# Two-bank score and index spans in the large attention tiles, and a reordered seam before the last attention

### What is the reference?

```
# iq, ik, iw: indexer queries, keys, weights; aq, ak, av: attention queries, keys, values
logits = relu(einsum('bqhd,bld->bqhl', iq, ik))
index  = einsum('bqhl,bqh->bql', logits, iw)           # masked by chunk
sel    = top_k(index, topk)                            # topk = 256
s      = einsum('bqkgd,bqnkd->bqkgn', aq, ak[sel]) * hd ** -0.5
o      = einsum('bqkgn,bqnkd->bqkgd', softmax(s), av[sel])
```

### Which lines change?

1. `wide(t)` holds for tiles 4 to 7 (640 to 1024 keys). There a score or an index product of a head is one span over two neighbouring PSUM banks: PE still writes it in two pieces, one per bank, and signals once, after the second; ACT (ReLU) and DVE (index sum, score pass) read the span with one instruction each. `take` hands out an even pair of banks and records who had them before. Index steps of these tiles take turns among six banks instead of seven, and their warm-up products use the bank of the next turn-back.
2. The seam: after tile 7's last score DVE completes tile 8's search, splits tile 8's queries, writes the bias, and only then normalises tile 7's attention, into `xin` instead of `probs[0]`; the wait of attend(8) for the store is gone.
3. Products placed between heads are moved: of the 24 products of the first retention projection (rq0) 16 stay in attend(7), at heads 1, 2, 4 and 6, and 8 come at the seam, after turn_back(7); the rq projections of tiles 5 to 7 are spread over heads 2 to 6 instead of 1 to 6, that of tile 8 over heads 2 to 5 instead of 1 to 4; both transposes of cached indexer keys come after head 2 of attend(6).

```
+def wide(t):
+    return BW < keys_of(t) <= 2 * BW
+def first_piece(n):
+    return -(-n // (2 * DEC)) * DEC
+def pieces_of(a, b):
+    return [(a, b)] if b - a <= BW else [(a, a + first_piece(b - a)), (a + first_piece(b - a), b)]
 def chunks_of(t):
     n = keys_of(t)
+    if wide(t):
+        return [(0, n)]
...
+FIRST_HERE = {1: (0, 4), 2: (4, 8), 4: (8, 12), 6: (12, 16)}
-SAMPLE_RQ = {1: (0, 2), 2: (2, 4), 3: (4, 6), 4: (6, 8)}
+SAMPLE_RQ = {2: (0, 2), 3: (2, 4), 4: (4, 6), 5: (6, 8)}
+AHEAD_PARTS = {2: (0, 5), 3: (5, 10), 4: (10, 15), 5: (15, 20), 6: (20, PRODUCTS)}
...
+        def ao_of(t):
+            return xin[:, 0:BW] if t == NT - 1 else probs[0][:, 0:BW]
...
-        bank = [ctx.enter_context(nc.psum_tensor(f"bank{b}", [P, BW], F32)) for b in range(NB)]
+        banks = ctx.enter_context(nc.psum_tensor("banks", [P, NB * BW], F32))
+        bank = [banks[:, b * BW:(b + 1) * BW] for b in range(NB)]
...
+        def take(key, b=None, among=NB - 1, pair=False):
             if b is None:
+                turn[0] += pair and turn[0] % among % 2
                 b = turn[0] % among
+                turn[0] += 1 + pair
+            covers = range(b, b + 1 + pair)
             use[key] = (b, uses[b])
+            before[key] = sorted({last_user[x] for x in covers if last_user[x]})
+            for x in covers:
+                last_user[x] = (b, uses[b])
             uses[b] += 1
...
+        def span(key, n):
+            if n <= BW:
+                return of(key)[:, 0:n]
+            start = (bank_use(key)[0] + 1) * BW - first_piece(n)
+            return banks[:, start:start + n]
...
             def index(t):
                 if 2 <= t < SAMPLE:
-                    keep_busy(("index", *index_steps(t)[0], t))
+                    keep_busy(("back", t - 2) if wide(t) else ("index", *index_steps(t)[0], t))
...
                     if kind == "score":
                         a, b = chunks_of(t)[n]
                         wait_free(pe, key)
-                        out = of(key)[:, 0:b - a]
-                        pe.matmul(out, aqT[:, h, :], kT_hi[:, kv, a:b], start=True, stop=False)
-                        pe.matmul(out, aqT[:, h, :], kT_lo[:, kv, a:b], start=False, stop=True).then_inc(*fills(key))
+                        for i, j in pieces_of(a, b):
+                            out = span(key, b - a)[:, i - a:j - a]
+                            pe.matmul(out, aqT[:, h, :], kT_hi[:, kv, i:j], start=True, stop=False)
+                            mm = pe.matmul(out, aqT[:, h, :], kT_lo[:, kv, i:j], start=False, stop=True)
+                        mm.then_inc(*fills(key))
...
             turn_back(NT - 1)
+            project_r("q", 0, False, (16, PRODUCTS))
             attend(SAMPLE)
...
-                if t:
+                if 0 < t < SAMPLE:
                     dve.wait_ge(ao_stored, 16 * t)
...
                 dve.wait_ge(ao_step, t + 1)
-                if t not in (NT - 2, SAMPLE):
+                if t == NT - 1:
+                    complete(SAMPLE, 8)
+                    lo_queries("turn_aq", SAMPLE, aqT)
+                    wait_drained(dve, last_score(t, heads - 1))
+                    choose(SAMPLE)
+                elif t not in (NT - 2, SAMPLE):
                     finish_choice(t + 1)
```

More of the change, by code:

```diff
@@ L95 @@
 BETWEEN_HEADS = {1: "kv", 5: "turn"}
+PRODUCTS = 3 * KD
 AHEAD_RQ = 5
 FIRST_RQ = {1: (0, 4), 2: (4, 8), 3: (8, 12), 4: (12, 16), 5: (16, 20), 6: (20, 24)}
-SAMPLE_RQ = {1: (0, 2), 2: (2, 4), 3: (4, 6), 4: (6, 8)}
+FIRST_HERE = {1: (0, 4), 2: (4, 8), 4: (8, 12), 6: (12, 16)}
+SAMPLE_RQ = {2: (0, 2), 3: (2, 4), 4: (4, 6), 5: (6, 8)}
+AHEAD_PARTS = {2: (0, 5), 3: (5, 10), 4: (10, 15), 5: (15, 20), 6: (20, PRODUCTS)}
 def ahead_parts(t):
-    return SAMPLE_RQ if t == SAMPLE else FIRST_RQ
-CACHED = {(NT - 2, 2): ("ci", 0), (NT - 2, 3): ("ci", 1), (NT - 1, 5): ("ck", 0), (NT - 1, 7): ("ck", 1)}
+    return SAMPLE_RQ if t == SAMPLE else AHEAD_PARTS
+CACHED = {(NT - 2, 2): ("ci", (0, 1)), (NT - 1, 5): ("ck", 0), (NT - 1, 7): ("ck", 1)}
 RETAINED = {(SAMPLE, 1): [("rk", 0)], (SAMPLE, 2): [("rk", 1)], (SAMPLE, 3): [("angles", 0)]}
@@ L145, in attention_order @@
             order.append(("between", "rq", (t + 2, ahead_parts(t + 2)[h])))
-        if t == NT - 1 and h in FIRST_RQ:
-            order.append(("between", "rq0", FIRST_RQ[h]))
+        if t == NT - 1 and h in FIRST_HERE:
+            order.append(("between", "rq0", FIRST_HERE[h]))
         if (t, h) in CACHED:
-            order.append(("between", *CACHED[t, h]))
+            name, which = CACHED[t, h]
+            order += [("between", name, n) for n in (which if name == "ci" else (which,))]
         if (t, h) in RETAINED:
@@ L196, in copy_order @@
     return order + [item[0] for item in held]
-PRODUCTS = 3 * KD
 AHEAD = {0: PRODUCTS, 1: PRODUCTS // 2}
@@ L419, in hybrid_stream_step @@
         rden = sb("rden", [P, AH])
-        ao = probs[0][:, 0:BW]
+        def ao_of(t):
+            return xin[:, 0:BW] if t == NT - 1 else probs[0][:, 0:BW]
         def idx_of(t):
@@ L535, in hybrid_stream_step @@
         use = {}
+        before = {}
+        last_user = [None] * NB
         turn = [0]
-        def take(key, b=None, among=NB - 1):
+        def take(key, b=None, among=NB - 1, pair=False):
             if b is None:
+                turn[0] += pair and turn[0] % among % 2
                 b = turn[0] % among
-                turn[0] += 1
+                turn[0] += 1 + pair
+            covers = range(b, b + 1 + pair)
             use[key] = (b, uses[b])
+            before[key] = sorted({last_user[x] for x in covers if last_user[x]})
+            for x in covers:
+                last_user[x] = (b, uses[b])
             uses[b] += 1
@@ L561, in take_attention @@
                 elif step[0] == "between" and step[1] not in ("weights", "rk", "angles", "aq", "rq0"):
-                    take((step[1], "A", step[2]), among=among)
+                    own = step[1] == "iq" and among == NB - 2
+                    take((step[1], "A", step[2]), NB - 2 if own else None, among)
                 elif step[0] in ("score", "turn"):
-                    take((*step, t), among=among)
+                    take((*step, t), among=among, pair=step[0] == "score" and wide(t))
             take(("attended", t), NB - 1)
@@ L572, in take_rows, with take_x @@
             take_turned(t)
-        def take_x(t):
+        def take_x(t, among=NB - 1):
             for half in range(2):
-                take((f"x{half}", "A", t))
+                take((f"x{half}", "A", t), among=among)
         take_x(0)
@@ L581, in hybrid_stream_step @@
             take(("aq", "A", t), NB - 1)
+            among = NB - 2 if wide(t) else NB - 1
             for kind, *step in index_order(t):
                 if kind == "index":
-                    take(("index", *step, t))
+                    take(("index", *step, t), among=among, pair=wide(t))
                 elif kind == "x":
-                    take_x(step[0])
+                    take_x(step[0], among)
                 elif kind == "fold":
@@ L592, in hybrid_stream_step @@
                 take_rows(1)
-            take(("turn_aq", "A", t), among=NB - 3 if t == SAMPLE else NB - 1)
+            among = NB - 3 if t == SAMPLE else NB - 2 if wide(t) else NB - 1
+            take(("turn_aq", "A", t), among=among)
             if t:
-                take(("back", t - 1), among=NB - 3 if t == SAMPLE else NB - 1)
+                take(("back", t - 1), among=among)
         take_attention(SAMPLE)
@@ L623, in wait_free @@
         def wait_free(eng, key):
+            if isinstance(key[-1], int) and key in use:
+                for b, n in before[key]:
+                    eng.wait_ge(drained[b], n + 1)
+                return
             b, n = bank_use(key)
@@ L878, in store_attended_sample @@
                         sp.dma_start(rows.rearrange("t (j a d) -> t j a d", a=2, d=HD)[:, :, a, :],
-                                     ao[a * DEC:(a + 1) * DEC, 0:AH // 2 * HD].rearrange("p (j d) -> p j d", d=HD))\
+                                     ao_of(SAMPLE)[a * DEC:(a + 1) * DEC, 0:AH // 2 * HD].rearrange("p (j d) -> p j d", d=HD))\
                           .then_inc(ao_sample_stored, 16)
@@ L1100, in index @@
                     wait_free(pe, key)
-                    out = of(key)[:, 0:b - a]
-                    pe.matmul(out, iqT[:, h, :], kiT_hi[:, a:b], start=True, stop=False)
-                    pe.matmul(out, iqT[:, h, :], kiT_lo[:, a:b], start=False, stop=True).then_inc(*fills(key))
+                    for i, j in pieces_of(a, b):
+                        out = span(key, b - a)[:, i - a:j - a]
+                        pe.matmul(out, iqT[:, h, :], kiT_hi[:, i:j], start=True, stop=False)
+                        mm = pe.matmul(out, iqT[:, h, :], kiT_lo[:, i:j], start=False, stop=True)
+                    mm.then_inc(*fills(key))
             def project_r(name, t, first=False, part=(0, PRODUCTS), begins="q"):
```

(15 more changed lines are left out.)

### What does the profiler show before the change?

How to read it: one execution, slowest core, us unless ns; L and a number is a source line. 1 busy time by engine, 2 the same in 40 slices (tenths; PEclk the granted TensorE clock), 3 DMA queues, 4 the chain that set the end, 5 groups by cost and what they waited for, 6 DMA issues and landing times.

```text
span 813.3 us, 12475 instructions
## 1 busy us (share of the span) xinstructions
PE 743.2 (91%) x4200; PEld 610.7 (75%) x4200; DVE 490.1 (60%) x1188; ACT 339.7 (42%) x771; POOL 168.1 (21%) x361
## 2 busy tenths in 40 slices
PE   5899988899999999987789999999989999999993
PEld 4677867677877877866677788888777788888882
DVE  6553787987777887879857433445755433333244
ACT  6655565746566576664654211111435111000120
POOL 1333324131222202220022222222230111100111
PEclk9998999999999999999979999999999999999997
DMA  9630312021202003041337422222666432233431
GB/s 289 227 111 24 103 35 85 24 71 35 78 23 91 10 26 79 18 131 27 93 110 211 139 72 71 84 98 84 213 215 207 160 127 83 91 107 108 129 104 39
DMA packets 38002, 81.93 MB, mean 101 GB/s; under 512 B 13825, under 2 KB 14993, under 8 KB 36673
## 3 DMA queue, kind: packets, MB, share of 16 engines
q1 hardware_dynamic: 31104, 61.91, 24.2%
q0 software_dynamic: 6416, 19.31, 7.4%
q10 hardware_dynamic: 432, 0.09, 0.1%
HBM read 59.71 MB, written 21.58 MB: 100 GB/s over the span
## 4 chain that ended last, share of the span: by engine, by line
PE 65%; DVE 14%; ACT 7%; issue 6%; DMA 6%; POOL 1%; DVEq 0%; SPq 0%; ACTq 0%; POOLq 0%
PE bank L997 45%; PE bank L1180 3%; PE bank L1017 3%; PE bank L1193 3%; DMA xT<-turned_x 2%; DVE probs L1933 2%; PE bank L1031 2%; DVE w_lo L1659 2%; DMA stage<-in_w_out 2%; PE bank L1102 2%; PE bank L1103 1%; DVE work L1765 1%; DVE idx L1746 1%; ACT w_hi L1338 1%; PE bank L1172 1%
## 5 line engine op out<-in xcount | busy, mean ns | idle before, releaser
L997 PE MATMUL bank<-w_hi,xT 128*128 128x512 f32 (+1 forms) x1040 | 334.6, 390 | 5.4 <-DVE xT L1692 2.6
L997 PEld LDWEIGHTS bank<-w_hi,xT 128*128 128x128 f32 x1040 | 193.2, 189 | 45.8 <-DMA xT<-turned_x 3.7
L997 PE MATMUL bank<-w_lo,xT 128*128 128x512 f32 (+1 forms) x520 | 199.9, 384 | 0.0
L997 PEld LDWEIGHTS bank<-w_lo,xT 128*128 128x128 f32 x520 | 98.4, 189 | 16.6
L997 PE MATMUL bank<-w_hi,mT 128*128 128x512 f32 x256 | 83.1, 397 | 1.2 <-DVE w_lo L1659 1.1
L1448 ACT ACTIVATE probs<-probs,low 128x128 f32<-128x128 f32 (+7 forms) x60 | 47.8, 801 | 40.4 <-DVE low L1933 40.4
L997 PEld LDWEIGHTS bank<-w_hi,mT 128*128 128x128 f32 x256 | 48.0, 188 | 14.2 <-DVE w_lo L1659 3.0
L1509 ACT ACTIVATE bank<-bank 128x384 f32<-128x384 f32 (+5 forms) x108 | 48.5, 476 | 21.6 <-PE bank L1103 21.1
L1180 PE MATMUL bank<-ident,probs 128*128 128x128 f32 (+1 forms) x284 | 44.5, 286 | 13.7 <-ACT probs L1448 13.4
L1343 ACT CAST mT<-bank 128x512 fp32r<-128x512 f32 x16 | 8.6, 588 | 105.0 <-PE bank L1031 105.0
L1746 DVE SCALAR_TENSOR_TENSOR idx<-bank,iw_s,idx 128x384 f32<-128x384 f32 (+5 forms) x84 | 48.3, 613 | 5.3 <-ACT bank L1509 2.8
(11 more groups left out here) (249 smaller groups left out, 1369.7 us busy)
## 6 DMA issues: line engine op xcount, KB each, us to landing
xT<-turned_x SPq DMA_DIRECT2D x34, 512.0 KB, 4.1
stage<-in_w_in SPq DMA_DIRECT2D x40, 256.0 KB, 2.8
turned_x<-xT SPq DMA_DIRECT2D x9, 1024.0 KB, 5.3
xin<-in_x_prompt SPq DMA_DIRECT2D x16, 256.0 KB, 3.9
y_row<-in_x_prompt SPq DMA_DIRECT2D x16, 256.0 KB, 5.1
stage<-in_w_out SPq DMA_DIRECT2D x16, 256.0 KB, 3.2
out<-y_row POOLq DMA_DIRECT2D x16, 256.0 KB, 2.4
early<-in_w_in SPq DMA_DIRECT2D x3, 1024.0 KB, 7.6
```

Source lines behind the costliest of these rows:

```text
L997: mm = pe.matmul(out, (lo if which == 2 else hi)[:, k, :], (w_lo if which == 1 else w_hi)[slot][:, k, 0:width], start=(i == 0), stop=(i == ...
```

### What were the times without the change?

| what | value |
|---|---|
| time, median of 3 runs | 814.54 us (813.28 to 816.92) |
| profiled execution's own time | 814.83 us |
| its span, mean granted clock | 813.3 us, 0.976 |
| PE busy | 743.2 us (91%) |
| DVE busy | 490.1 us (60%) |
| ACT busy | 339.7 us (42%) |
| POOL busy | 168.1 us (21%) |
| chain that ended last | PE 65%, DVE 14%, ACT 7%, issue 6%, DMA 6% |

### What happened to the run time?

New time over old: 1.0062, so slower.

The kernel after took 820.75 us (median of 6 runs, 817.55 to 821.58), the kernel before 814.32 us (6 runs, 813.28 to 816.92). The ratio is 1.0062, with a 95% interval of 1.0042 to 1.0083: slower by 0.6%, or 5 us by the ratio and 6.4 us by the medians.

The account below looks back on a forecast made before the run. PE was taken to bound the whole span, but DVE to set the pace in attend(7). Gains of 2 + 0.5 + 1.9 + 0.6 + 1.5 = 6.5 us gave 808 us, with a range of 801 to 815 us.

Parts of the forecast that it names:

- The step that failed: In the index steps: the wide sums win on DVE, but PE sets their pace; no term in the sum.
- Attends 4 and 5: There PE has little idle time, so a faster DVE should buy nothing.
- The counter-case: Wide steps: PE waits 0.15 us in each of 64, seam's gain halved, about 822 us; slower by over 0.5%: chance 0.13.
- attend(7), 2 us: In attend(7): wide score passes save DVE nearly 0.4 us per head, 3 us in all, capped by PE's idle time.
- attend(6), 0.5 us gained: In attend(6): the wide span may give 0.5 us.
- The seam, 1.9 + 0.6 + 1.5 = 4.0 us: At the seam: three gains, from an earlier score pass, moved products and a higher clock.
- The 1.9 us for the earlier score pass: At the seam: with the split put forward and the store's wait gone, the first score pass starts about 1.9 us earlier.
- The 0.6 us for the moved products: The 8 products moved to the seam fill idle time and leave attend(7) less PE work: 0.6 us.
- The term for the clock: From 409 to 417 us: moved products may hold the clock up, about 3 us at full speed, half counted: 1.5 us.

Follow-up runs that it names:

- the seam alone: The kernel before with the seam reordered, no wait for the store and 8 products moved to the seam, no wide span: 811.70 us, ratio 0.9972.

### Why was the prediction wrong?

The forecast was 808 us and faster; the kernel took 820.75 us and was slower.

**The main cause.** Wide index spans need pairs of banks, and that changed which banks the index steps get. With the index products alone put back to one bank each, and all else of the change kept, the kernel took 809.69 us: they cost 11.1 us by the medians (9 us by ratios taken against the kernel before). Half of it, 5.7 us (4.2 us by the ratios), comes from the start of the index of tiles 4 and 5. There the first pair of tile 4 fell on the bank of the turn-back and the second pair of tile 5 on that of the turned queries. DVE frees these banks late, after it has chosen the keys, for the one with the normalising of an attention and for the other with the split of the queries. PE's next product was the one that needed the bank, so it stood idle for 4.34 and 2.36 us, and ran at half clock after the first wait (0.50 over 4 us). Before, these banks came sixth and seventh in tile 4, and the wait was 1.17 us. With only these two late banks moved under the third pair of both tiles the kernel took 815.09 us.

The other half, 5.4 us (4.9 us by the ratios), comes with the bank lost from the rotation: one-bank chunks that took turns among six banks rather than seven took 815.16 us against 809.69 us, with no wide index span at all.

How those 5.5 us come about is only in part seen. By the traces six banks fall 0.8 us behind seven by the end of index(6), 1.7 us more by the start of index(7), and 0.9 us in attend(6). At the start of index(7) PE waited 1.64 us for the same copy in both kernels, and behind it the clock fell to half for 3.4 us with six banks and stayed at 1.00 with seven. In attend(6) PE waits 2.8 us with six banks for a bank that a score pass held, and with seven 2.6 us for an index sum at the attention's start, where six has 0.3 us. Over the attentions more clock was not granted with six (6.8 us against 3.4 us, summed as below). Why the clock fell in the one and not in the other stays open.

**The step that failed.** "The index sums win as well on DVE, but PE sets their pace": the wide index was put at nothing in the sum, and it cost 11.1 us. Attends 4 and 5 were given nothing either way. That PE sets the pace in the index is so while it has a free bank. The step treated the index as a place where nothing is won, and so didn't ask what the pairs do to the order in which banks come back. The change to the hand-out (`among` six in place of seven, `pair=wide(t)`) was in the diff. Following `take` through one tile would have shown the first pair of index(4) on the turn-back's bank.

**The counter-case** had the right side and nearly the time, 822 us, but by luck, as its mechanism wasn't there. It wanted 0.15 us in each of 64 steps, 9.6 us in all, because two banks come free together. Wide pairs and single banks out of the same six took 815.09 and 815.16 us, so a cost of that size isn't there. A few long waits, and half clock behind some of them, made the time.

**attend(7), 2 us**: held. A score pass of 1024 columns measured 1.220 us, as worked out, and attend(7) became 2.4 us shorter. The 8 products that left it have no part in that: with the seam alone, and those products moved, attend(7) took as long as before. DVE was busy 15.04 of 16 us there, so grouping work on it paid. The Trainium skill, page "Perfetto Trace Analysis", section "Optimizing Scalar/DVE Operations", says that grouping into larger operations can help where the engine is saturated, and that breaking instructions up may help where ScalarE or VectorE isn't saturated but causes bubbles on other engines. The trace agrees with the first in attend(7). In the index DVE is the less busy one (1.90 of 4 us from 154 to 158 us, with PE at 4.00), which is nearer to the second case; there the two times show no cost of the width (815.09 against 815.16 us), and the banks that it took cost the time.

**attend(6), 0.5 us gained**: it became 2.0 us longer. A product of another projection waited 2.69 us for a bank held by a score pass, and the granted clock was 0.66 over the 5 us behind it. With the narrow index on seven banks it still was 0.5 us longer, so no run shows the gain.

**The seam, 1.9 + 0.6 + 1.5 = 4.0 us**: the first exponential of the last attention came 2.6 us earlier by the trace, and the seam alone made the kernel 2.4 us faster (811.70 against 814.07 us). The 1.9 us for the earlier score pass were there. The 0.6 us for the moved products were not, as attend(7) took as long as before with them alone. The term for the clock was mis-sized: PE waited 3.78 us for the queries' split before and only 1.27 us now, but then 2.23 us for the first exponential, and the clock still fell (0.81 and 0.85 over the next 10 us). From the first to the second exponential of the last attention it took 3.99 us before and 3.97 us after. With the seam alone the clock stayed at 1.00 from 405 to 425 us, and the same stretch took 3.10 us. So a full clock was worth 0.9 us there in place of 1.5, and the kernel after didn't get it.

The gains came to 4.4 us in the runs (2.4 for the seam, 2.0 for the scores with the respread products) where 6.5 were forecast; with the index left narrow, the 809.69 us measured are near the forecast 808.

### What carries over to other kernels?

When a change alters how many buffers take turns or how many one step takes, list which buffer each step gets, who frees it and when; here a first step that landed on a buffer freed late stopped PE for 4.34 us, though DVE and ACT had less to do. Keep the width where the reading engine is saturated, and don't pay for it with a buffer where the writing engine sets the pace. The Trainium skill, page "Perfetto Trace Analysis", section "Matmul Optimizations", asks to make sure that all 8 PSUM banks are used. Here the runs agree: one bank fewer in the index rotation cost 5.5 us of 810.

### What did the runs show that was not expected?

- A wait can cost more than its length. In the kernel before, with only the order of the banks changed so that the warm-up products and the first index product of tiles 4 and 5 meets the turn-back's bank, PE waited 4.23 and 2.58 us. The two starts lost 7.9 us by the trace for 5.6 us of added waiting, with the granted clock at 0.51 and 0.57 over about 4 us each. The whole kernel took 828.69 us, 14.6 us more, and the clock not granted, (1 − PEclk) × length summed over windows of 2 us from 40 to 480 us, rose from 12.0 to 18.8 us. Part of the loss came far from the edit: the last attention began 12.2 us late and ended 14.5 us late. How that part follows from the two waits isn't shown.
- The sum of clock not granted doesn't order the kernels by itself: 12.0 us before, 10.2 after, 6.8 with the late banks moved under the third pair, 6.8 with one-bank index chunks among six banks, 3.4 with the same among seven, and 3.4 with the seam alone. The kernel after lost less clock than the one before and was slower; its waits themselves were longer.
- Longer spans cost what their columns cost: score passes of 384 and 512 columns took 556 and 688 ns, and those of 640, 768, 896 and 1024 columns, over two banks, 824, 956, 1088 and 1220 ns. That is 132 to 136 ns for each 128 columns, with no step where the second bank begins.
